# The chunk loop of a recurrent time-mixing layer in another order: scores, initial blocks, update signals and right sides

### What is the reference?

```python
def step(state, inp):
    r_t, w_t, k_t, v_t, kk_t, a_t = inp
    sa = jnp.einsum('bhij,bhj->bhi', state, -kk_t)
    state = (state * w_t[:, :, None, :]
             + sa[..., None] * (kk_t * a_t)[:, :, None, :]
             + v_t[..., None] * k_t[:, :, None, :])
    return state, jnp.einsum('bhij,bhj->bhi', state, r_t)
...
_, y = lax.scan(step, s0, (seq_first(r), seq_first(decay), seq_first(k),
                           seq_first(v), seq_first(kk), seq_first(iclr)))
```

### Which lines change?

The score products and their masks now run by kind (all of `ab`, both halves, then all of `cr`) with a counter for each kind, where they ran by half. The initial `xm` of the next turn is made in the middle of this turn, after the first level's updates, into a second buffer that lies in a finished part of `f1`; turn 0's is made before the loop. The updates of `xm` and of `zm` each raise a counter of their own (`xr`, `zr`), where one counter was raised after both. The right-side products and their copies move from between the first level's two kinds of products to the last level, in between its smaller products. The core of the diff (the old TensorE loop stands in the listing above):

```diff
@@ -941,15 +941,17 @@
...
-        xm, zm, pm, lt = (alloc(nc, st, n, [P, 2, 4, Q]) for n in ("xm", "zm", "pm", "lt"))
+        xm0, zm, pm, lt = (alloc(nc, st, n, [P, 2, 4, Q]) for n in ("xm", "zm", "pm", "lt"))
...
+        flat = b["f1"][:].rearrange("p a q -> p (a q)")
+        sp = flat[:, 0:RW * P].rearrange("p (j h n) -> p j h n", h=2, n=64)
+        xms = xm0[:], flat[:, RW * P:2 * RW * P].rearrange("p (g h q) -> p g h q", g=2, h=4)
...
             @block.vector
             def _(eng):
+                def start_x(m):
+                    for gi in range(2):
+                        one, mask = block_diagonal(xpk, 2 * m + gi)
+                        eng.tensor_tensor(split(xms[m % 2][:, gi]), one, mask, ALU.mult).then_inc(xi, 1)
+
                 eng.memset(sp, 0.0).then_inc(sw, 1)
+                start_x(0)
                 eng.wait_ge(sw, 1)
                 for m in range(4):
-                    for gi in range(2):
-                        it = 2 * m + gi
-                        bk = banks[gi]
-                        at_least(eng, qr, NL * 2 * m)
-                        one, mask = block_diagonal(xpk, it)
-                        eng.tensor_tensor(split(xm[:, gi]), one, mask, ALU.mult).then_inc(xz, 1)
-                        eng.wait_ge(sc, it + 1)
-                        at_least(eng, yr, it - 1)
-                        mask = over(s.consts[:, CONST_COLS["upper"]:CONST_COLS["upper"] + 2 * Q], 4)
-                        for n, dst in ((0, ab), (2, cr)):
+                    xm = xms[m % 2]
+                    mask = over(s.consts[:, CONST_COLS["upper"]:CONST_COLS["upper"] + 2 * Q], 4)
+                    for n, dst, scored, masked in ((0, ab, sa, ma), (2, cr, sc, mc)):
+                        for gi in range(2):
+                            it = 2 * m + gi
+                            eng.wait_ge(scored, it + 1)
+                            at_least(eng, yr, it - 1)
                             eng.tensor_tensor(dst[:, gi].rearrange("p h a q -> p h (a q)"),
-                                              bk[:, n:n + 2, :].rearrange("p a (h q) -> p (a h) q", h=2),
-                                              mask, ALU.mult).then_inc(mk, 1)
+                                              banks[gi][:, n:n + 2, :].rearrange("p a (h q) -> p (a h) q", h=2),
+                                              mask, ALU.mult).then_inc(masked, 1)
                     for q in range(FIRST, LEVELS):
                         for gi in range(2):
                             bk = banks[gi]
                             eng.wait_ge(qr, NL * 2 * m + 2 * (q - FIRST) + gi + 1)
-                            eng.wait_ge(xz, (NL + 1) * 2 * m + 2 * (q - FIRST) + gi + 1)
                             if q == FIRST:
-                                eng.wait_ge(zz, 2 * m + gi + 1)
+                                eng.wait_ge(xi, 2 * m + gi + 1)
+                                eng.wait_ge(zi, 2 * m + gi + 1)
+                            else:
+                                eng.wait_ge(xr, (NL - 1) * 2 * m + 2 * (q - 1 - FIRST) + gi + 1)
+                                eng.wait_ge(zr, NL * 2 * m + 2 * (q - 1 - FIRST) + gi + 1)
                             if q < LEVELS - 1:
                                 eng.tensor_tensor(xm[:, gi], xm[:, gi], bk[:, 2, :].rearrange("p (h q) -> p h q", h=4),
-                                                  ALU.subtract)
+                                                  ALU.subtract).then_inc(xr, 1)
                                 part = (slice(0, P), slice(0, Q))
                             else:
                                 part = upper
                             eng.tensor_tensor(zm[part[0], gi, :, part[1]], zm[part[0], gi, :, part[1]],
-                                              four(bk, 3)[part[0], :, part[1]], ALU.subtract).then_inc(xz, 1)
+                                              four(bk, 3)[part[0], :, part[1]], ALU.subtract).then_inc(zr, 1)
+                        if q == FIRST and m < 3:
+                            start_x(m + 1)
...
-                            n = NL * 2 * m + 2 * (q - FIRST) + gi
+                            it, n = 2 * m + gi, NL * 2 * m + 2 * (q - FIRST) + gi
                             eng.wait_ge(pr, n + 1)
                             at_least(eng, qr, n - 1)
                             rs, cs = lower if q == LEVELS - 1 else (slice(0, P), slice(0, Q))
                             eng.activation(pm[rs, gi, :, cs], four(banks[gi], 1)[rs, :, cs], ACT.Copy).then_inc(pc, 1)
-                        if q == FIRST:
-                            for gi in range(2):
-                                it = 2 * m + gi
+                            if q == LEVELS - 1:
...
+                def scores(m, n, src, scored):
+                    toks = slice(m // 2 * Q, (m // 2 + 1) * Q)
                     for gi in range(2):
                         it = 2 * m + gi
                         bk = banks[gi]
-                        at_least(eng, yc, it - 1)
-                        at_least(eng, sw, min(it - 1, 4) + 1 if it > 1 else 0)
-                        toks = slice(c * Q, (c + 1) * Q)
-                        for n, src in ((0, bb), (2, u[:, K0:K0 + RW, :])):
-                            for j, hh, h in heads(it):
-                                ins = eng.matmul(bk[:, n + hh, (h % 2) * 2 * Q:(h % 2 + 1) * 2 * Q], src[rows(hh), j, toks],
-                                                 kr[rows(hh), j, c].rearrange("p a q -> p (a q)"), start=True, stop=True)
-                        ins.then_inc(sc, 1)
-                    for q in range(FIRST, LEVELS):
+                        if n == 0:
+                            at_least(eng, yc, it - 1)
+                        else:
+                            at_least(eng, sw, min(it - 1, 4) + 1 if it > 1 else 0)
+                        for j, hh, h in heads(it):
+                            ins = eng.matmul(bk[:, n + hh, (h % 2) * 2 * Q:(h % 2 + 1) * 2 * Q], src[rows(hh), j, toks],
+                                             kr[rows(hh), j, m // 2].rearrange("p a q -> p (a q)"), start=True, stop=True)
+                        ins.then_inc(scored, 1)
+
+                def products(m, gi, q):
+                    it, bk, xm = 2 * m + gi, banks[gi], xms[m % 2]
+                    if q < LEVELS - 1:
+                        eng.wait_ge(ltr, (NL - 1) * 2 * m + 2 * (q - FIRST) + gi + 1)
+                    if q == FIRST:
+                        eng.wait_ge(xi, it + 1)
+                        eng.wait_ge(ma, it + 1)
+                    else:
+                        eng.wait_ge(xr, (NL - 1) * 2 * m + 2 * (q - 1 - FIRST) + gi + 1)
+                    for h in range(4):
+                        if q < LEVELS - 1:
+                            ins = eng.matmul(bk[:, 1, h * Q:(h + 1) * Q], lt[:, gi, h, :], xm[:, gi, h, :],
+                                             start=True, stop=True)
+                        else:
+                            ins = eng.matmul(four(bk, 1)[end, h, top], ab[top, gi, h, 0, end], xm[top, gi, h, top],
+                                             start=True, stop=True)
+                    ins.then_inc(pr, 1)
+
+                def joins(m, gi, q):
+                    it, n, bk = 2 * m + gi, NL * 2 * m + 2 * (q - FIRST) + gi, banks[gi]
+                    eng.wait_ge(pc, n + 1)
+                    if q == FIRST:
+                        eng.wait_ge(zi, it + 1)
+                        eng.wait_ge(mc, it + 1)
+                    else:
+                        eng.wait_ge(zr, NL * 2 * m + 2 * (q - 1 - FIRST) + gi + 1)
+                    for h in range(4):
+                        if q < LEVELS - 1:
+                            eng.matmul(bk[:, 2, h * Q:(h + 1) * Q], zm[:, gi, h, :], pm[:, gi, h, :],
+                                       start=True, stop=True)
+                            ins = eng.matmul(bk[:, 3, h * Q:(h + 1) * Q], pm[:, gi, h, :], zm[:, gi, h, :],
+                                             start=True, stop=True)
+                        else:
+                            ins = eng.matmul(four(bk, 3)[top, h, end], pm[end, gi, h, top], zm[end, gi, h, end],
+                                             start=True, stop=True)
+                    ins.then_inc(qr, 1)
+
+                def right_sides(m, gi):
+                    it, c = 2 * m + gi, m // 2
+                    eng.wait_ge(mc, it + 1)
+                    for j, hh, h in sorted(heads(it)):
+                        out = banks[gi][:, 0, column(h):column(h) + 64]
+                        if c == 1 and hh == 0:
+                            if h == 0:
+                                eng.wait_ge(sw, it - 2)
+                            eng.matmul(banks[gi][:, 0, column(h):column(h) + 128], kr[:, j, c, 0, :],
+                                       sp[:, j].rearrange("p h n -> p (h n)"), start=True, stop=False)
+                        hd = 2 * j + hh
```

(38 more changed lines are left out.)

### Where does the old version spend its time?

How to read it: one execution, slowest core, us unless ns; L and a number is a source line. 1 busy time by engine, 2 the same in 40 slices (tenths; PEclk the granted TensorE clock), 3 DMA queues, 4 the chain that set the end, 5 groups by cost and what they waited for, 6 DMA issues and landing times. The chain is left out here.

```text
span 2966.1 us, 60381 instructions
## 1 busy us (share of the span) xinstructions
PE 2842.9 (96%) x24198; PEld 2790.0 (94%) x24198; DVE 1836.1 (62%) x2183; ACT 1236.0 (42%) x1485; POOL 383.0 (13%) x501
## 2 busy tenths in 40 slices
PE   8999587999997999999999999999999999999997
PEld 8998486899997999999999999999999999999997
DVE  6657744777543565655555676798657655765664
ACT  5343211354333444343434454534454443444443
POOL 0000121020001015810182120000110000010011
PEclk9999788999999999999999999999999999999999
DMA  6663000456651656676566655545555665556564
GB/s 230 193 195 128 15 1 1 143 199 197 195 188 62 196 188 199 192 237 195 187 197 196 230 193 168 207 171 185 172 198 183 199 195 191 196 194 194 184 200 141
DMA packets 138270, 514.02 MB, mean 173 GB/s; under 512 B 15345, under 2 KB 15601, under 8 KB 136817
## 3 DMA queue, kind: packets, MB, share of 16 engines
q1 hardware_dynamic: 138096, 511.58, 52.7%
HBM read 503.12 MB, written 8.40 MB: 172 GB/s over the span
## 5 line engine op out<-in xcount | busy, mean ns | idle before, releaser
L656 PE MATMUL acc<-a,hi 128*128 128x256 f32 x5504 | 1526.8, 277 | 23.1 <-DVE lo L463 21.2
L657 PE MATMUL acc<-a,hi 128*128 128x256 f32 x5504 | 1521.4, 276 | 0.0
L658 PE MATMUL acc<-a,lo 128*128 128x256 f32 x5504 | 1521.3, 276 | 0.0
L463 DVE TENSOR_TENSOR lo<-raw,hi 128x1024 fp32r<-128x1024 f32 x704 | 897.7, 1291 | 678.1 <-ACT hi L371 676.5
L656 PEld LDWEIGHTS acc<-a,hi 128*128 128x128 f32 x5504 | 1035.1, 188 | 27.3 <-issue 21.6
L657 PEld LDWEIGHTS acc<-a,hi 128*128 128x128 f32 x5504 | 1035.2, 188 | 0.8 <-issue 0.5
L658 PEld LDWEIGHTS acc<-a,lo 128*128 128x128 f32 x5504 | 1035.2, 188 | 0.0
L371 ACT ACTIVATE hi<-raw 128x1024 fp32r<-128x1024 f32 x704 | 734.1, 1057 | 649.1 <-PE acc L658 627.2
L608 POOL TENSOR_TENSOR a<-th,a 128x512 f32 (+1 forms) x64 | 84.9, 1327 | 1381.2 <-ACT a L416 1381.1
L463 DVE TENSOR_TENSOR lo_x<-raw_x,hi_x 128x1024 fp32r<-128x1024 f32 x128 | 162.3, 1281 | 117.5 <-ACT hi_x L371 117.5
L656 PE MATMUL acc<-a,hi_in 128*128 128x256 f32 x768 | 213.7, 278 | 10.2 <-DVE lo_in L463 10.2
(11 more groups left out here) (476 smaller groups left out, 2869.9 us busy)
## 6 DMA issues: line engine op xcount, KB each, us to landing
raw<-in_ffn SPq DMA_DIRECT2D x256, 512.0 KB, 4.2
raw_in<-in_w_in SPq DMA_DIRECT2D x96, 512.0 KB, 4.2
raw<-in_w_in SPq DMA_DIRECT2D x92, 512.0 KB, 3.6
raw<-in_up_gate SPq DMA_DIRECT2D x88, 512.0 KB, 4.4
raw<-in_up_val SPq DMA_DIRECT2D x88, 512.0 KB, 4.4
raw<-in_down SPq DMA_DIRECT2D x88, 512.0 KB, 4.2
raw_x<-in_wq SPq DMA_DIRECT2D x32, 512.0 KB, 4.4
raw_x<-in_wk SPq DMA_DIRECT2D x32, 512.0 KB, 4.3
```

The lines of the kernel that those rows point to most:

```text
L463: eng.tensor_tensor(self.lo[:, slot, :], self.raw[:, slot, :], self.hi[:, slot, :].bitcast(F32), ALU.subtract).then_inc(self.s_lo, 1)
L656: eng.matmul(out, self.hi[:, slot, cols], a[:, 0, :], start=opens, stop=False)
L657: eng.matmul(out, self.hi[:, slot, cols], a[:, 1, :], start=False, stop=False)
L658: ins = eng.matmul(out, self.lo[:, slot, cols], a[:, 0, :], start=False, stop=closes)
```

### What were the times without the change?

| | |
|---|---|
| time, median of 3 | 2967.31 us |
| span of the profiled execution | 2966.1 us |
| TensorE matmul busy, whole span | 2842.9 us (96%) |
| VectorE busy, whole span | 1836.1 us (62%) |
| ScalarE busy, whole span | 1236.0 us (42%) |
| GpSimd busy, whole span | 383.0 us (13%) |
| the stage's first score matmul starts at | 346.41 us |

### What was expected?

The prediction took an engine-hopping chain as the bound, with TensorE waiting, then running at reduced clock. About 6 us a turn, 24 us in four, plus 6 us for the clock gave 30 us less: 2937 us, 2927 to 2950 us 8 times in 10.

### Did it help?

Change in run time: -1.1%.

The changed kernel takes 2933.9 us, the median of 4 executions (2932.4 to 2935.63 us), against 2968.01 us for the kernel before (4 executions, 2962.93 to 2970.5 us). The ratio is 0.9893, with a 95% interval of 0.9882 to 0.9905: 34.1 us less. It was forecast at 2937 us, with 2927 to 2950 us.

What follows compares the result with a forecast made beforehand.

Steps and rivals of the forecast that it cites:

- The chain before the first joins gets shorter: Before each turn's first joining products: the second half's `ab` mask starts about 3.3 us earlier, the joins 5.8 us earlier.
- Taking the right-side products out from between the first products and the joins: First level: joins no longer follow the right sides, 2.5 us there before; in the last level they cost about 0.5 us.
- About 0.6 us a turn for the single signal: At level 5 the second half's product no longer waits for the `zm` update: 0.6 us less.
- The moved products and signals worth 24 us, the clock 6 us more: Whole stage: about 6 us a turn, 24 us in four turns, plus 6 us from a clock that falls less often.
- The way to a slower end: Early `xm` blocks delay level 5, right sides the solution: 1.7 us lost a turn, near 2974 us; chance of slower 0.02.
- Nothing behind the stage takes the gain back: After the stage: the 30 us gain stays whole, because no transfer runs in the stage.

### Why was the prediction right, and where its sizes were off?

The main cause of the 34 us is that TensorE no longer waits inside this stage. Its waits there fell from 18.9 us to none, and because it no longer waits, its clock stays at full speed: the loss to half speed (length times the missing share of the clock) fell from 19.9 to 3.2 us. The stage fell from 141.87 to 107.59 us, of which TensorE's matmuls fill 105.86 us. That the clock is a cause of its own, and not only a companion, was shown by putting unused products into the waits of the kernel before: in the same order, and with more work, its stage fell by 16.4 us and the kernel took 2953.33 us, against 2964.34 us for the kernel before beside it.

- **The chain before the first joins gets shorter.** Right in direction and in size. The forecast had the second half's mask 3.3 us earlier, its first product 3.2 us earlier and the joins 5.8 us earlier; in turn 1 they came 3.3, 3.2 and 5.9 us earlier. With the scores and masks by half again and the initial blocks made in the turn, waits of 10.8 us came back and the kernel took 2946.55 us.
- **Taking the right-side products out from between the first products and the joins saves about 2.5 us a turn, and they cost about 0.5 us in the last level.** This step was mis-sized. With the right sides alone put back the kernel took 2934.51 us against 2933.9 us, and a turn 0.2 us more. They are work that TensorE has to do somewhere. Part of what the forecast booked as their removal was half clock: the second half's right sides took 1.91 us in the kernel before and 1.10 us in the changed one.
- **About 0.6 us a turn for the single signal.** Right: with each product waiting for the update of `zm` again, TensorE waited 2.3 us in four turns, and the kernel took 2934.35 us, a difference that the times don't resolve.
- **The moved products and signals worth 24 us, the clock 6 us more.** The mis-sized terms. The waits measured 18.9 us and the clock 16.6 us. The forecast's own figure for the clock, 17 us lost at half speed, was close; then it was cut to 6 us, as partly counted already and because the stage still starts slow, while the 24 us were kept whole. One term was 5 us too large, the other 11 us too small; that half of the error cancelled, so that 30 us came near 34 us, was luck.
- **The way to a slower end: early blocks delay the level-5 update, the right sides delay the solution by 2.5 us.** The first did not happen: the early blocks run where VectorE waits anyway, and in turn 1 it still waited 0.55 us behind them. The second happened in a small part: in turn 1 the solution starts 4.17 us after the last level's first product, against 3.44 us in the kernel before, 0.7 us more and far less than was gained ahead of it.
- **Nothing behind the stage takes the gain back.** Right: 34.3 us less in the profiled stage, 34.1 us less in the kernel by the medians.

The parts don't add up, and the forecast treated them as if they did. Undoing order and early blocks costs 12.7 us, undoing the place of the right sides or the single signal costs under 1 us each, yet order and early blocks alone, with those two undone together, reached only 2944.31 us, 10.4 us above the whole change. In the profiled executions the difference is in the clock: with both undone the stage has 0.5 us more of waits than the two single undoings together, but loses 13.5 us to half speed, against 3.2 us with the whole change. In the last level, where the products are small, either the right sides fill the waits or the single signals leave only 0.18 us; with one of the two the clock was 1.00 in turns 1 to 3, and with neither it was 0.89 in each. Waits add; the half speed that comes with them does not.

The Trainium skill, in "TensorE: Matmul & The Clock Gate", section "A second HAM failure mode: psum-queue depth-cycling", describes a bf16 kernel in which short, frequent idling between groups of matmuls makes the clock swing between its two levels. This case's traces, of 32-bit products, agree: no wait inside the stage before was longer than 2.2 us, and its granted clock was 0.86, with 1.00 in turns 1 to 3 once the waits were filled or gone.

### What carries over to other kernels?

In a stage of short products, count TensorE's waits and its half-speed time as two separate terms, each from its own view, and do not cut one because the other is large. A move of work on the engine that sets the time gained next to nothing here by itself (0.6 us for the right sides); it gains when the work lands in a wait, and most when it keeps the clock up. Where one change has several parts, expect those that feed the clock to stand in for each other, so that undoing one at a time shows less than the whole.

### What did the runs show of the hardware that was not expected?

Half speed can come behind very short waits. With order and early blocks alone, no wait inside the stage was longer than 0.8 us and all of them summed to 6.1 us, but the clock was 0.89 in each of turns 1 to 3. With order and early blocks undone and the rest of the change kept, with waits of up to 2.2 us ahead of the large products and none in the last level, it was 0.96 over the stage.

What decides is open. In the first of these, 64x64 products stand around the last waits ahead of the drop; whether they matter was not isolated by a run of its own. And the same waits do not always bring it: in turn 0 of that execution they stand in the last level too, and the clock was 1.00 from 353.0 to 375.8 us. With the right sides alone put back, it fell once in turn 0 (0.62 from 370.0 to 374.5 us), behind waits of only 0.18 us. The times with order and early blocks alone also scattered by 14.8 us, against 1.6 to 8.7 us for the other variants and 7.6 to 13.6 us for the kernel before, which in its profile ran at half speed for a part of each turn as well.
